# Query and key blocks: where natural x is asked for and squared, how deep results are staged, and the order of the small products

### What does this kernel compute?

```python
h = rmsnorm(x, g_mix)                                   # sequence of 4096, width 2048, chunks of 64
c_q, c_kv, k_rope, q_d, k_d, v_d, q_idx, k_idx, w_idx = split(h @ w_in)   # 512, 256, 64, 3 x 1024, 1024, 64, 16
q = rmsnorm(c_q, g_cq) @ w_qb                           # 8 heads: 128 nope (QN) + 64 rope (QR)
kv = rmsnorm(c_kv, g_ckv) @ w_kvb
# rope on q_rope, k_rope, and on the first quarter of the heads of q_d, k_d, q_idx, k_idx
score = sum_h w_idx[h] * relu(q_idx[h] . k_idx)         # 16 heads
sel = top 256 of score among the allowed key chunks     # found by an 18 step bisection of a threshold
x = x + concat(mla(q, kv, k_rope), sparse(q_d, k_d, v_d, sel)) @ w_out
# then cross attention to 256 memory tokens, an MLP of 8192, and a last rmsnorm
```

### Which lines change?

The natural x of all 1024 queries is asked for at once, in the first block, into memory that the key weights use later; each tile is squared in one instruction of 2048 columns. The key weights are asked for behind the last C step, behind P 1 and behind P 2. The squares of the first eight key tiles (six before) move from block 2 to blocks 3 and 4. QR and its transposes stand among the P steps of blocks 2 and 3, QN behind block 2. TP stands two steps behind its P (one before), with three buffers ahead of it and four behind it (two and two before), and Qr is stored once. The fold of the V weights moves into the key block, w_kvb's fold to position 60.2. In the key block the squares are spaced by the distance of the A steps, natural x is asked for right behind the square before, and the last query block has weight 13 (9 before).

```diff
--- before.py
+++ after.py
@@ query block, first products @@
+            xnq = wk[:].rearrange("p c n -> p (c n)")[:, 0:32768].bitcast(F32).rearrange("p (s d) -> p s d", s=NQ)
...
                     sp.dma_start(out=pow2_t[:], in_=pow2).then_inc(s_pow.up(16), 16)
+                    w.wait_ge(in_q[0], 32)
+                    for s in range(NQ):
+                        sp.dma_start(out=xnq[:, s, :], in_=xq[s * 128:(s + 1) * 128, :]).then_inc(xq_in[s].up(16), 16)
@@ query block, order of the steps @@
                 if s >= 2:
-                    order += [("P", 1, s - 2)] + ([("TP", 1, s - 3)] if s >= 3 else [])
-            order += [("TC", 7), ("F", 2), ("P", 1, 6), ("TP", 1, 5), ("FB",), ("F16",), ("P", 1, 7), ("TP", 1, 6)]
+                    order += [("P", 1, s - 2)] + ([("TP", 1, s - 4)] if s >= 4 else [])
+            order += [("TC", 7), ("F", 2), ("P", 1, 6), ("TP", 1, 4), ("FB",), ("F16",), ("P", 1, 7), ("TP", 1, 5)]
+            after = {}
+
+            def put(b, s, *es):
+                after.setdefault((b, s), []).extend(es)
+
             for s in range(NQ):
-                order += [("P", 2, s), ("TP", 2, s - 1) if s else ("TP", 1, 7)] + ([("SK", s)] if s < 6 else [])
-            order += [("QR", 0), ("TP", 2, 7), ("W16",)]
-            for s in range(1, NQ):
-                order += [("QR", s), ("QN", s - 1, 0), ("TR", s - 1), ("QN", s - 1, 1), ("FK", 0, 2 * s - 2), ("FK", 0, 2 * s - 1)] + ([("F", 3)] if s == 6 else [])
-            order += [("QN", 7, 0), ("TR", 7), ("QN", 7, 1), ("FK", 0, 14), ("FK", 0, 15)]
-            for s in range(NQ):
-                order += [("P", 3, s)] + ([("TP", 3, s - 1)] if s else []) + [("FK", 1, 2 * s), ("FK", 1, 2 * s + 1)] + ([("F", 4)] if s == 6 else [])
-            for s in range(NQ):
-                order += [("P", 4, s), ("TP", 4, s - 1) if s else ("TP", 3, 7)]
-                order += [("FK", 2, 4 * (s - 4) + i) for i in range(4)] if s >= 4 else []
-            order += [("TP", 4, 7)]
+                b, at_ = 2 + s // 4, 2 * (s % 4) + 1
+                put(b, at_, ("QR", s))
+                put(b + (at_ == 7), (at_ + 2) % 8 if at_ < 6 else 1, ("TR", s))
+                put(2, s, ("FK", 0, 2 * s), ("FK", 0, 2 * s + 1))
+                put(4, s, ("FK", 1, 2 * s), ("FK", 1, 2 * s + 1))
+                put(3 + s // 4, 2 * (s % 4), ("SK", s))
+            put(2, 7, ("W16",))
+            put(3, 6, ("F", 4))
+            back = [("TP", 1, 6), ("TP", 1, 7)]
+            for b in (2, 3, 4):
+                for s in range(NQ):
+                    order += [("P", b, s), back.pop(0)] + after.get((b, s), [])
+                    back.append(("TP", b, s))
+                if b == 2:
+                    order += [("F", 3)]
+                    for h in range(8):
+                        order += [("QN", h, 0), ("QN", h, 1)]
+            order += back
@@ query block, buffers: tok 2 to 3, ist 2 to 4, rst one for all queries @@
-                tok = [space1.take(BF16, 512) for _ in range(2)]
+                tok = [space1.take(BF16, 512) for _ in range(3)]
...
-                ist = [space1.take(BF16, 4, 128) for _ in range(2)]
+                ist = [space1.take(BF16, 4, 128) for _ in range(4)]
+                rst = space1.take(BF16, 4, NQ * 128)
@@ query block, key weights asked for @@
-                    pool.dma_start(out=wk[:, :, 0:384], in_=wk_side[:, 0:384].rearrange("(c p) n -> p c n", p=128)).then_inc(wp_in.up(16), 16)
-                    pool.dma_start(out=wk[:, :, 384:1408], in_=wk_side[:, 384:1408].rearrange("(c p) n -> p c n", p=128)).then_inc(wd_in.up(16), 16)
                     for e in order:
                         if e[0] == "C":
...
+                            if s == 7:
+                                pool.dma_start(out=wk[:, :, 0:384], in_=wk_side[:, 0:384].rearrange("(c p) n -> p c n", p=128)).then_inc(wp_in.up(16), 16)
...
                             if s == 7 and b in (1, 2):
                                 w.wait_ge(p_full, last[b] - NQ + 1)
                                 block_in(b + 2)
-                                if b == 2:
+                                if b == 1:
+                                    pool.dma_start(out=wk[:, :, 384:1408], in_=wk_side[:, 384:1408].rearrange("(c p) n -> p c n", p=128)).then_inc(wd_in.up(16), 16)
+                                else:
                                     pool.dma_start(out=wk[:, :, 1408:2432], in_=wk_side[:, 1408:2432].rearrange("(c p) n -> p c n", p=128)).then_inc(wv_in.up(16), 16)
@@ query block, squares: one of 2048 columns for each query tile @@
                         if e[0] == "C":
                             s = e[1]
-                            square(stq[:, s, :])
+                            w.wait_ge(xq_in[s], 16)
+                            act.activation(out=xnq[:, s, :], in_=xnq[:, s, :], func=AF.Square, scale=D ** -0.5, accum_out=stq[:, s, 0:1]).then_inc(x_sq.up(), 1)
@@ key block, order of the steps @@
-        W_ = [2, 3, 4, 5, 6, 7, 8, 9]
+        W_ = [2, 3, 4, 5, 6, 7, 8, 13]
...
-                if t >= 6:
-                    at(a_pos[t] - 7.0 + 0.5 * half, "SQ", t, half)
+                if t >= 8:
+                    at(a_pos[t] - 3.0 - (2 - half) * 0.5 * (a_pos[t] - a_pos[t - 1]), "SQ", t, half)
...
-            at(a_pos[t] + 1.2, "CN", t)
+            at(a_pos[t] + 1.7, "CN", t)
...
+        for c in range(16):
+            at(-8.0 + 0.5 * c, "FV", c)
+        at(60.2, "FW")
         order = [e for _, _, e in sorted(events)]
+        squares = [e[1:] for e in order if e[0] == "SQ"]
+        for k, (t, half) in enumerate(squares):
+            order.insert(0 if k == 0 else order.index(("SQ",) + squares[k - 1]) + 1, ("NL", t, half))
@@ key block, sync: natural x is asked for at NL, right behind the square before @@
-                        if kind == "SQ":
+                        if kind == "NL":
@@ key block, vector: folds of the V weights (FV) and of w_kvb (FW) @@
+                        if kind == "FV":
+                            c = e[1]
+                            w.wait_ge(wv_in, 16)
+                            dve.tensor_scalar(out=wk[:, c, 1408:2432], in0=wk[:, c, 1408:2432], scalar1=gm[:, c:c + 1], scalar2=None, op0=ALU.mult).then_inc(v_fold.up(), 1)
+                        elif kind == "FW":
+                            w.wait_ge(kv_in, 16)
+                            for c in range(2):
+                                op = dve.tensor_scalar(out=wkv[:, c, :], in0=wkv[:, c, :], scalar1=gk[:, c:c + 1], scalar2=None, op0=ALU.mult)
+                            op.then_inc(kv_fold.up(), 1)
@@ key block, tensor @@
+                                if i >= 2:
+                                    w.wait_ge(v_fold, 16)
```

More of the change, by code:

```diff
@@ L197, in build_program @@
             "in_q0", "in_q1", "in_q2", "in_q3", "w_in0", "w_in1", "wp_in", "wd_in", "wv_in2", "xa_in0", "xa_in1", "xb_in0", "xb_in1", "sq_done")
+        xq_in = sems.long(*["xq_in%d" % s for s in range(NQ)])
         in_q, w_in, xa_in, xb_in = (in_q0, in_q1, in_q2, in_q3), (w_in0, w_in1), (xa_in0, xa_in1), (xb_in0, xb_in1)
@@ L393, in build_program @@
                 w16 = space4.take(BF16, 16, 16)
-                (w16_in, wqb_in, p_full, p_ev, x_sq, x_var, x_rs, k_sq, k_var, k_rs, k_n, r_mul, r_add, t_full, t_ev, folded, st_tp0, st_tp1,
+                (w16_in, wqb_in, p_full, p_ev, x_sq, x_var, x_rs, k_sq, k_var, k_rs, k_n, r_mul, r_add, t_full, t_ev, folded, st_tp0, st_tp1, st_tp2, st_tp3,
                  st_qr, st_qn0, st_qn1, xn_in0, xn_in1) = sems(
                     "w16_in", "wqb_in", "p_full", "p_ev", "x_sq", "x_var", "x_rs", "k_sq", "k_var", "k_rs", "k_n", "r_mul", "r_add", "t_full", "t_ev", "folded",
-                    "st_tp0", "st_tp1", "st_qr", "st_qn0", "st_qn1", "xn_in0", "xn_in1")
-                xn_in, st_tp, st_qn = (xn_in0, xn_in1), (st_tp0, st_tp1), (st_qn0, st_qn1)
-                halves = [(0, s, i) for s in range(NQ) for i in range(2)] + [(1, t, i) for t in range(6) for i in range(2)]
+                    "st_tp0", "st_tp1", "st_tp2", "st_tp3", "st_qr", "st_qn0", "st_qn1", "xn_in0", "xn_in1")
+                xn_in, st_tp, st_qn = (xn_in0, xn_in1), (st_tp0, st_tp1, st_tp2, st_tp3), (st_qn0, st_qn1)
+                halves = [(t, i) for t in range(8) for i in range(2)]
                 @block.sync
@@ L407, in natural @@
                         for _ in range(n):
-                            k, (key, s, i) = next(jobs)
+                            k, (s, i) = next(jobs)
                             if k >= 2:
[L410 to L414, removed]
+                                w.wait_ge(x_sq, NQ + k - 1)
+                            sp.dma_start(out=xn[k % 2], in_=x_all[s * 128:(s + 1) * 128, i * 1024:(i + 1) * 1024]).then_inc(xn_in[k % 2].up(16), 16)
                     for e in order:
+                        if e == ("P", 3, 0):
+                            natural(2)
                         if e[0] == "TP":
@@ L420, in _ @@
```

(64 more changed lines are left out.)

### What does the profiler show before the change?

How to read it: one execution, slowest core, us unless ns; L and a number is a source line. 1 busy time by engine, 2 the same in 40 slices (tenths; PEclk the granted TensorE clock), 3 DMA queues, 4 the chain that set the end, 5 groups by cost and what they waited for, 6 DMA issues and landing times. The chain is left out here.

```text
span 3110.3 us, 44371 instructions; the slowest of 8 cores (3088.7 to 3110.3 us)
## 1 busy us (share of the span) xinstructions
PE 2594.0 (83%) x14880; PEld 1250.2 (40%) x14880; DVE 1435.9 (46%) x2565; ACT 1078.7 (35%) x1593; POOL 567.7 (18%) x1556
## 2 busy tenths in 40 slices
PE   3365838987797998884799988987899999999998
PEld 1122413332333333332466666443344444444443
DVE  5012304544455665786455477334335243342535
ACT  2222125554454555411444588212211211112112
POOL 1235546442323242221000000000000000000000
PEclk8677869998898999987999999998999999999999
DMA  9957354554343343233401293611364454444523
GB/s 153 197 122 132 68 124 97 104 98 75 73 84 80 72 90 68 36 62 61 112 2 28 89 207 94 163 26 30 54 90 73 82 82 82 67 72 79 82 55 122
DMA packets 197163, 270.82 MB, mean 87 GB/s; under 512 B 58448, under 2 KB 158032, under 8 KB 191440
## 3 DMA queue, kind: packets, MB, share of 16 engines
q0 software_dynamic: 86096, 145.07, 29.8%
q1 hardware_dynamic: 110848, 122.92, 14.9%
HBM read 374.69 MB, written 38.34 MB: 133 GB/s over the span
## 5 line engine op out<-in xcount | busy, mean ns | idle before, releaser
L1659 DVE TENSOR_TENSOR x<-pw,x 128x512 f32<-128x512 f32 x544 | 374.0, 691 | 608.1 <-PE pw L1732 509.5
L1046 PE MATMUL pm<-wk,QdT 128*128 128x512 bf16 x2048 | 506.3, 395 | 7.1 <-ACT m L909 6.2
L1788 PE MATMUL pq<-OT,regM 128*128 128x512 bf16 x2048 | 449.7, 381 | 7.4 <-ACT regM L1632 5.2
L1732 PE MATMUL pw<-regM,QdT 128*128 128x512 bf16 x2048 | 444.5, 379 | 0.0
L983 DVE TENSOR_SCALAR_CACHE_REDUCE OT<-OT,bis 128x2048 uint8<-128x2048 f32 (+3 forms) x216 | 390.9, 1810 | 18.9 <-DVE OT L983 1.4
L1228 ACT ACTIVATE P<-pS 128x1024 bf16<-128x1024 f32 (+7 forms) x352 | 284.6, 830 | 170.1 <-PE pS L1368 143.0
L919 ACT ACTIVATE regM<-pz 128x1024 bf16<-128x1024 f32 x288 | 288.3, 1021 | 130.0 <-PE pz L1074 129.7
L1638 ACT ACTIVATE pq<-pq 128x512 f32<-128x512 f32 x128 | 74.5, 582 | 685.2 <-PE pq L1788 685.2
L1046 PEld LDWEIGHTS pm<-wk,QdT 128*128 128x128 bf16 x2048 | 205.3, 101 | 257.9 <-issue 43.9
L1788 PEld LDWEIGHTS pq<-OT,regM 128*128 128x128 bf16 x2048 | 201.3, 98 | 252.2 <-issue 15.0
L1732 PEld LDWEIGHTS pw<-regM,QdT 128*128 128x128 bf16 x2048 | 200.1, 98 | 241.9
(11 more groups left out here) (229 smaller groups left out, 2653.0 us busy)
## 6 DMA issues: line engine op xcount, KB each, us to landing
m<-x_all SPq DMA_DIRECT2D x64, 512.0 KB, 4.3
QdT<-xT POOLq DMA_DIRECT2D x64, 512.0 KB, 6.3
regM<-w_up POOLq DMA_DIRECT2D x16, 2048.0 KB, 17.5
regM<-w_down POOLq DMA_DIRECT2D x16, 2048.0 KB, 13.8
Vd_scr<-regM SPq DMA_DIRECT2D x16, 516.0 KB, 10.8
V<-Vd_scr SPq DMA_DIRECT2D x8, 1032.0 KB, 7.6
m<-xq SPq DMA_DIRECT2D x16, 512.0 KB, 9.7
wk<-wk_side POOLq DMA_DIRECT2D x2, 4096.0 KB, 67.4
```

Source lines behind the costliest of these rows:

```text
L1046: op = pe.matmul(pm[u % 2][:], lhsT=xB[t % 2][:, c, :], rhs=wk[:, c, 384 + 512 * i:896 + 512 * i], start=c == 0, stop=c == 15)
L1659: dve.tensor_tensor(out=xs_, in0=pw[k % 4][:], in1=xs_, op=ALU.add).then_inc(added.up(), 1)
L1732: op = pe.matmul(o_, lhsT=aT[ch % 2][:, fb, qs], rhs=wd[ch % 2][:, fb, g * 512:(g + 1) * 512], start=4 * i + fb == 0, stop=4 * i + fb == n ...
L1788: op = pe.matmul(pq[:, b * 512:b * 512 + 512], lhsT=wu[ch % 2][:, c, fb * 128:(fb + 1) * 128], rhs=hT[:, c, half * 512:half * 512 + 512], ...
```

### What were the times without the change?

| | |
|---|---|
| median of 3 runs | 3109.71 us (3103.43 to 3121.8) |
| profiled execution, its own time | 3111.85 us |
| its span | 3110.3 us (cores: 3088.7 to 3110.3) |
| granted TensorE clock, mean of the cores | 0.927 to 0.933 |
| PE / DVE / ACT / POOL busy | 83% / 46% / 35% / 18% of the span |
| largest DMA queue | q0, 145.07 MB, 29.8% of 16 engines' span |

### What happened to the run time?

Change in run time: -5.1%.

| | before | after |
|---|---|---|
| median | 3109.71 us in front of the change (3115.76 with one more run) | 2951.99 us (2950.26 to 2959.77, 4 runs) |
| ratio to before | | 0.9492, 95% interval 0.9451 to 0.9533 |
| span of the profiled core | 3110.3 us | 2958.2 us |
| granted TensorE clock, by core | 0.927 to 0.933 | 0.942 to 0.951 |

A forecast was written before the change was run, and what follows sets the result against it. It took TensorE as nowhere the limit in the stages touched; until 180 us, busy DMA queues and ScalarE waiting for x. Six terms summed to -125 us, 110 kept: 3000 us from 3110, 8 in 10 between 2955 and 3050.

The forecast's parts named there:

- The step that failed: Whole kernel: the change acts in the first 475 us of 3110 and at the key block's end; the rest stands.
- The c_q steps: Term 1, until 180 us: key weights, 5.8 MB or 36 us of transfer, move later and x lands earlier: about -45 us.
- Block 2: Term 2, second query block, 65 us for 43.8 of TensorE: no squares now, but four rope products on GpSimd: -20 us.
- the products QR and QN out of c_q: Term 3, 65 us stretch: eight ropes go under the P products, QN stays bound by two store buffers: -30 us.
- Blocks 3 and 4: Term 4, query blocks, 70 us at 63.6 busy: they take the other four ropes and eight squares: +10 us.
- what the forecast said of all of them: Opening claim on the stages: nowhere there is TensorE the limit.
- The first keys: Term 5, 95 us with 42.3 busy: x and squares come earlier, but the V fold is added: -20 us.
- The last bisection: Term 6, key block's end: TensorE waits 26.9 us for it; weight 13 starts it earlier: -20 us.
- The way to a slower kernel that the forecast named: First seven query blocks: weight 13 squeezes scores and bisections; if VectorE's chain binds, +77 us, about 3130 us; slower: chance 0.03.

### Why the forecast had the direction right and the place of the gain wrong

The forecast was 3000 us in a range of 2955 to 3050; 2952.0 was measured, 48 us below the likeliest time and 3 us below the range's low end. It counted on 125 us in six terms and kept 110. Faster, and by several per cent, held. Where the time came from did not.

**The step that failed: that the change acts in the first 475 us and at the end of the key block, and the rest stands.** The main cause of the measured gain is the end of ScalarE's waits for natural x in the key block, which had held TensorE; it lies in what was taken for the rest. The whole key block, from its first product to the first of the attention, took 1089 us and now takes 961: 128 us. Of these, 114 lie between ScalarE's copy of the first query block's scores and that of the eighth's (824 us before, 711 now), a stretch that also holds some 150 fewer of TensorE's 4240 products, as the last query block now starts earlier. In the key block ScalarE squares the natural rows of x and works off the relu of the scores in one order. Before, each half tile of x was asked for where its square stood, and ScalarE waited 173.0 us for these; the score products waited 66.2 us for ScalarE. Now x is asked for right behind the square before, and the squares are evenly spaced: 4.9 and 8.9 us. TensorE's waits for ScalarE in the key block fell from 120.3 to 36.4 us in all. With the key block's new order (early asking, spacing, weight 13, later normalisation of c_kv) put alone into the kernel before, the time fell to 2987.6 us, 118 of the 158; with early asking alone it fell to 3049.5 us, some 57; with early asking taken out of the changed kernel it rose by 34 to some 2985 us. Of the 125 us that the key block lost in the kernel that had its new order alone, 105 were idle time of TensorE and 20 its own products, at a granted clock of 0.94 instead of 0.89. Both waits stood in the page of the kernel before, 173.0 us at the squares of the key block and 66.2 us at the score products. The forecast read the same kind of line for the query block and never priced this one. The Trainium skill, DMA: Bandwidth & Descriptors, Rules for kernel authors, has the general rule: issue a DMA early, compute, and wait for its semaphore late. The traces agree: early asking alone took ScalarE's waits for x from 173.0 to 93.0 us, and with the squares spaced as well 4.9 were left.

**Open within the main cause.** Early asking alone gives 57 us, the whole new order 118. The other 61 belong to the spacing of the squares, to the weight, or to the two together; neither was run alone in the kernel before. The traces show what went in this second step: 35 us of TensorE's waits for ScalarE (69.7 to 34.5) and 24 of its waits for VectorE (69.0 to 45.1). The second part looks like the weight's, since with weight 9 in the changed kernel TensorE's waits for VectorE went back from 48.2 to 69.6 us; but there its waits for ScalarE fell by 16 us, and the time stayed. In the changed kernel, taking back the spacing cost 15 us and taking back the weight nothing, so the parts don't add up. That the later normalisation of c_kv is the missing part was tested and fell: moved alone it gave at most 9 us in the kernel before, and moved back it cost nothing in the changed one.

**The c_q steps, forecast at -45 us, gave -14** (end of block 1's products, 185.2 to 171.5 us). The forecast took this stretch for bound by transfers, 19.8 MB at 160 GB/s, with ScalarE 54.5 us idle for natural x. Of these 54.5 us, 30.4 were waits for key x and came only behind 180 us, in block 2. Two more things were missed. The 8 MB of query x now compete with the first weights, and the first products end at 82.0 us instead of 57. And once x is there, the steps go no faster than 11.8 us each (13.5 before): P, the product of a query tile in block 1, waits for the normalised c_q of the tile two further on; its result is scaled by ScalarE ahead of the next square, and that square leads over GpSimd (the rms factor) and VectorE (the normalisation) back to the next P. With 71 GB/s moved in this stretch now, transfers don't bind it. Asking for x behind the weights ended the first products at 57.7 us and still changed nothing, because the stores of the rope tables then queued behind x for 34.4 us and held the end of the first block to some 87 us. Beside the loads of x, which go out on SyncE's queue, the first weights on GpSimd's queue took 47.2 us to land instead of 28.9. The Trainium skill, DMA: Bandwidth & Descriptors, Queues, rings and completion order, says that each DMA engine takes packets in turn from the queues that have work for it. The trace agrees, with 47.2 us against 28.9.

**Block 2, forecast -20, gave -20** (58 to 38 us); **the products QR and QN out of c_q, forecast -30, gave -21** (68 to 47 us, now QN alone): TensorE stood 25.3 us for ScalarE's copies, and those 38.5 us for their two store buffers. Here the mechanism was right. **Blocks 3 and 4, forecast +10, took +33** (72 to 105 us). The term had the right sign and a third of the size. TensorE was busy 63.6 of 70 us there before, so it was the limit of this stage, against what the forecast said of all of them; now it waited 26.6 us for rope on GpSimd, ScalarE 23.1 us for natural x of the squares that moved here, and the granted clock was 0.89. So the stages ahead of the key block gave 22 us together, where 85 had been forecast.

**The first keys, forecast -20, gave -21** up to ScalarE's copy of the first query block's scores (101.7 to 81.1 us from the start of the key block).

**The last bisection, forecast -20, gave nothing.** TensorE's wait for it did fall from 26.9 to 12.4 us, but with weight 9 put back into the changed kernel the time was 2955 us, no difference: the denser order ahead costs 16 us of waits for ScalarE (36.4 against 20.1). The way to a slower kernel that the forecast named, VectorE's chain pressed into fewer steps at the price of 77 us, did not come either.

### What carries over to other kernels?

Price every wait in the page that the change touches, and above all one on an engine that serves TensorE in order: a load that is asked for where it is used stops all that stands behind it there. With one buffer, asking early left half of the waits here (93.0 of 173.0 us) while two uses stood side by side; with the uses spaced too it left 4.9. And idle time of an engine is no gain in itself: 57 us less of VectorE's waits were worth 9 us at most, while 80 us less of ScalarE's took 57 us off the time.

### What did the runs show of the hardware?

A small store issued right behind large loads on the same queue lands late: with the 8 loads of 1 MB of query x issued just ahead of them, the two 512 KB stores of the rope tables took 34.4 us to land instead of 8.3, and landed about when the last of the loads had (84 to 88 us). And TensorE's products became cheaper when its gaps closed: the same 4240 products of the key block took 864.4 us at a mean granted clock of 0.89 and 844.9 us at 0.94.
